# Expert scores kept on the chip: copied where the convolution's diagonals lie, and each half's best 16 searched as the copies come

### What is the reference?

```python
q = (hf @ w_query).reshape(-1, PEER_HEADS, 2, PEER_HALF)
s = jnp.einsum('nhpk,hpmk->nhpm', q, sub_keys)          # 8 heads x 2 halves x 128 scores a row
sv, si = lax.top_k(s, PEER_TOPK)                        # best 16 of each half
comb = (sv[:, :, 0, :, None] + sv[:, :, 1, None, :]).reshape(-1, PEER_HEADS, 256)
cidx = (si[:, :, 0, :, None] * N_KEYS + si[:, :, 1, None, :]).reshape(-1, PEER_HEADS, 256)
fv, fpos = lax.top_k(comb, PEER_TOPK)                   # best 16 of the 256 sums
eid = jnp.take_along_axis(cidx, fpos, axis=-1)
gate = jax.nn.softmax(fv, axis=-1)
a = jnp.einsum('phkd,pd->phk', u_table[ex], hx)         # per block of 128 rows
act = jax.nn.gelu(a, approximate=False) * gx
out = jnp.einsum('phk,phkd->pd', act, v_table[ex])
```

### What was edited?

The scores no longer go to DRAM. ScalarE copies those of block 1 into `s_mem` for all four parts, and those of blocks 2 to SB by turns into two halves of `dring`, the 8-tile buffer in which the convolution's diagonal matrices lie while a group's mixer runs. For these blocks VectorE does the four half searches (`key_tops`) in one step in the slot after the scores, and keeps the best 16 and their indices in `tops` or a piece of `s_mem` until the search of the sums. ScalarE's copy of scores waits until the buffer's last searches are done, and its first diagonals of group 2 until group 1's searches are. The layout changes with it: at most one "s" step a slot, the room of group 2 is 4.6 instead of 4.4 (a sample block's query counts half), searches may begin 1 slot behind the scores instead of 4, and those of block 1 begin at slot 24 instead of 18. In the prologue the parts of blocks 0 and 1 come in another order, and two modulations and two key transposes move ahead. The diff without SyncE's dispatch of the removed transfers:

```diff
@@ -48,7 +48,7 @@
 NG = len(GROUPS)
 GROUP_OF = {b: g for g, bs in enumerate(GROUPS) for b in bs}
 PASSES = [[bs[i:i + 2] for i in range(0, len(bs), 2)] for bs in GROUPS]
-ROOM = [None, 4.8, 4.4]
+ROOM = [None, 4.8, 4.6]
 MAXP = 3 * P
 MAXN = MAXP + S
 W_IN, W_OUT, W_Q = (2, 1, 0), (0, 1), (0, 1, 2, 3)
@@ -86,11 +86,10 @@
-SCORES = [(0, 0), (1, 0), (0, 1), (1, 1), (2, 0), (2, 1), (3, 0), (3, 1)]
+SCORES = [(0, 0), (1, 0), (2, 0), (0, 1), (1, 1), (2, 1), (3, 0), (3, 1)]
 SCORES += [(part, b) for bs in GROUPS[1:] for part in range(PARTS) for b in bs]
 SCORE_NO = {x: i for i, x in enumerate(SCORES)}
-SPILLS = [x for x in SCORES if x[1]]
-SPILL_NO = {x: i for i, x in enumerate(SPILLS)}
 TOPS = [(part, b) for b in range(NB + 1) for part in range(PARTS)]
 TOP_NO = {x: i for i, x in enumerate(TOPS)}
@@ -107,12 +106,17 @@
     return out
+def first_piece(b):
+    return 0 if b < 2 else 2
 def top_steps(todo):
     out = []
     for i, x in enumerate(todo):
         was = todo[i - 1:i]
-        out += [("top", *x, 0)] + [("exp", *w) for w in was] + [("top", *x, 1), ("top", *x, 2)] + [("nrm", *w) for w in was]
+        out += [("top", *x, j) for j in range(first_piece(x[1]), 1)] + [("exp", *w) for w in was]
+        out += [("top", *x, j) for j in range(max(1, first_piece(x[1])), 3)] + [("nrm", *w) for w in was]
         last = [w[1] for w in was if w[0] == PARTS - 1]
         out += [("turn", b) for b in last] + [("top", *x, i) for i in range(3, PIECES)] + [("turned", b) for b in last]
     b = todo[-1][1]
@@ -131,7 +135,7 @@
     out += [("in", g, m, h, c) for m in range(3) for h in range(2) for c in range(G)] + [("box", g)]
     out += [("conv", g, c, i) for c in range(G) for i in range(4)]
     out += [("pool", g, c) for c in range(G)]
-    out += [("mean", g), ("gap", 1), ("centre", g), ("gap", 1), ("square", g), ("gap", 1), ("var", g), ("gap", 1), ("silu", g), ("gap", 1)]
+    out += [("mean", g), ("gap", 2 if g == 1 else 1), ("centre", g), ("gap", 1), ("square", g), ("gap", 1), ("var", g), ("gap", 1), ("silu", g), ("gap", 1)]
     for n, bl in enumerate(PASSES[g]):
         out += [("out", b, n, i, h) for i in range(2) for h in range(2) for b in bl]
         for b in bl:
@@ -159,7 +163,7 @@
     def cost(i):
         if i[0] in COST_BLOCK:
             return COST_BLOCK[i[0]] * sum(rows(b) for b in GROUPS[i[1]]) / P
-        return COST.get(i[0], 0)
+        return COST.get(i[0], 0) / (2 if i[0] == "q" and i[2] == SB else 1)
     def fill(items, at, room):
@@ -168,13 +172,15 @@
             if i[0] == "gap":
                 at = max(at, last + i[1])
                 continue
+            if i[0] == "s":
+                at = max(at, scored.get("last", 0) + 1)
             while load[at] >= (room if at >= NCH else 8):
                 at += 1
             slots[at].append(i)
             load[at] += cost(i)
             last = at
             if i[0] == "s":
-                scored[i[1:]] = at
+                scored[i[1:]] = scored["last"] = at
         return at
     def spread(items, s0, s1):
@@ -184,13 +190,14 @@
             if i[0] == "gap":
                 at = max(at, last + i[1])
                 continue
-            if i[0] == "top" and i[3] == 0 and i[1:3] in scored:
-                at = max(at, scored[i[1:3]] + 4)
+            if i[0] == "top" and i[3] == first_piece(i[2]) and i[1:3] in scored:
+                at = max(at, scored[i[1:3]] + 1)
             last = int(at)
             slots[last].append(i)
             if i[0] == "top":
                 at += max(s1 - at, 1) / n
                 n -= 1
+        return last
     at = 5
     for g in range(1, NG):
@@ -200,9 +207,9 @@
         at = fill(steps, at, ROOM[g])
     spread(top_steps([(part, 0) for part in range(1, PARTS)]), 0, 18)
     slots[5] += [("exp", 0, 0), ("nrm", 0, 0)]
-    for b in range(1, NB):
-        spread(top_steps([(part, b) for part in range(PARTS)]), 18 + 30 * (b - 1), 18 + 30 * b)
-    spread(top_steps([(part, SB) for part in range(PARTS)]), 18 + 30 * LAST, NB * NCH - 3)
+    last = 0
+    for b in range(1, NB + 1):
+        last = spread(top_steps([(part, b) for part in range(PARTS)]), max(last, 24 + 30 * (b - 1)), min(24 + 30 * b, NB * NCH - 3))
     return slots
@@ -211,7 +218,6 @@
           u_table, v_table, g_final, y_prompt, y_sample, pool_prompt, conv_prompt, pool_sample, conv_sample):
     x1_dram = nc.dram_tensor("x1_scratch", [NT, D], F32, kind="Internal").ap()
     h2_dram = nc.dram_tensor("h2_scratch", [NB + 1, P, D], F32, kind="Internal").ap()
-    s_dram = nc.dram_tensor("score_scratch", [NB + 1, PARTS, P, 4 * NKEY], F32, kind="Internal").ap()
     mod_dram = nc.dram_tensor("mod_scratch", [12, P, P], F32, kind="Internal").ap()
     with ExitStack() as ctx:
         def sb(name, shape, dt=F32):
@@ -280,7 +286,7 @@
         st = sb("st", [P, 6])
         qt = sb("qt", [P, 2, 4, P])
         s_mem = sb("s_mem", [P, 4, 4, NKEY])
-        s_sb, s_out = s_mem[:, 0:2], s_mem[:, 2:4]
+        tops = sb("tops", [P, PARTS, 2, 4 * K])
         work = sb("work", [P, 2 * K * K])
         comb, comb_rep, s_rep = work[:, 0:K * K], work[:, K * K:2 * K * K], work[:, K * K:K * K + NKEY]
         hot = work[:, :].rearrange("p (a b c) -> p a b c", a=2, b=K)
@@ -303,6 +309,8 @@
         actt = sb("actt", [P, P])
         XB, XW = 24, 280
+        s_two = dring[:, :, :].rearrange("p (i a) k -> p i a k", i=2)
         act_x = sb("act_x", [P, 2, 4, XW])
         xflat = act_x[:, :, :, :].rearrange("p a j c -> p (a j c)")
@@ -366,8 +374,6 @@
         mod_last = sem("mod_last")
         x1_stored = [sem(f"x1_stored{i}") for i in range(2)]
         h2_stored = [sem(f"h2_stored{i}") for i in range(2)]
-        s_stored = [sem(f"s_stored{i}") for i in range(2)]
-        s_in = [sem(f"s_in{i}") for i in range(2)]
         st_stored, y_stored = sem("st_stored"), sem("y_stored")
         const_ready, csil_ready, ct_ps, ct_ready, par_ps, par_ready, key_ps, key_ready, wp_ready = (
@@ -400,7 +406,19 @@
         def s_at(part, b):
-            return s_sb[:, TOP_NO[part, b] % 2] if b else s0[:, part]
+            return s_two[:, SCORE_NO[part, b] % 2] if b > 1 else s_mem[:, part] if b else s0[:, part]
+        TOP_MEM = {2: 4, 3: 0, 4: 1, 5: 2, 6: 3, 7: 4, SB: 0}
+        def best(part, b):
+            if b < 2:
+                return sv[:, :, :], si[:, :, :]
+            q = TOP_MEM[b]
+            m = tops[:, part] if q == 4 else s_mem[:, q].rearrange("p a m -> p (a m)").rearrange("p (r v k) -> p r v k", r=PARTS, v=2)[:, part]
+            return m[:, 0].rearrange("p (a k) -> p a k", a=4), m[:, 1].bitcast(U32).rearrange("p (a k) -> p a k", a=4)
         def norm_tile(b):
...
@@ -472,24 +489,9 @@
                         transfers[s_ + 2].append(("mod2",))
                 elif kind == "turn2" and step[1] < LAST:
                     transfers[s_ + 1].append(("xr", XNO["x1", step[1]] + 2))
-                elif kind == "s":
-                    transfers[s_ + 1].append(("spill", *step[1:]))
-                    spilled[step[1:]] = s_ + 1
                 elif kind == "state_out":
                     transfers[s_ + 1].append(("state", step[1]))
         transfers[12].append(("mod",))
-        for s_, todo in enumerate(steps):
-            for step in todo:
-                if step[0] == "top":
-                    part, b, i = step[1:]
-                    n = TOP_NO[part, b] + 2
-                    if i == 3 and n < len(TOPS) and n >= PARTS + 2:
-                        at = max(s_ + 1, spilled[TOPS[n]] + 1)
-                        transfers[at].append(("scores", *TOPS[n]))
-                        loaded_at[TOPS[n]] = at
-                    elif i == 0 and n >= PARTS + 4:
-                        assert loaded_at[part, b] < s_, (part, b)
         def tile_source(i):
             t = TILES[i]
@@ -586,18 +588,6 @@
                 for q in range(P // rows(p)):
                     n = rows(p)
                     sp.dma_start(h2[q * n:(q + 1) * n, p % 2], h2_dram[p, 0:n]).then_inc(h2_in, 16)
-            def spill(part, b):
-                n = SPILL_NO[part, b]
-                sp.wait_ge(s_taken, SCORE_NO[part, b] + 1)
-                sp.dma_start(s_dram[b, part], s_out[:, n % 2].rearrange("p a m -> p (a m)")).then_inc(s_stored[n % 2], 16)
-            def scores_load(part, b):
-                i, n = TOP_NO[part, b], SPILL_NO[part, b]
-                sp.wait_ge(s_stored[n % 2], 16 * (n // 2 + 1))
-                if i >= PARTS + 2:
-                    sp.wait_ge(s_used, i - 1)
-                sp.dma_start(s_sb[:, i % 2].rearrange("p a m -> p (a m)"), s_dram[b, part]).then_inc(s_in[i % 2], 16)
             def y_load(b):
                 sp.wait_ge(x1_stored[b % 2], 16 * (b // 2 + 1))
@@ -678,16 +668,6 @@
                     x1_store(1)
                     xr_load(4)
                     xr_load(5)
-                elif i == TILE_NO["q", 0, 3, 1]:
-                    spill(0, 1)
-                elif i == TILE_NO["ada", 10, 0]:
```

(70 more changed lines are left out.)

### Where does the old version spend its time?

The page is one execution under the profiler, slowest core; times in us unless marked ns, Lnnn a source line. Parts: engine busy times, 40 slices in busy tenths (PEclk is TensorE's granted clock), DMA queues, the critical chain, the costliest instruction groups (busy, mean ns, idle before and its releaser), DMA issues.

```text
span 3515.6 us, 30421 instructions
## 1 busy us (share of the span) xinstructions
PE 2227.8 (63%) x9719; PEld 979.6 (28%) x9719; DVE 2135.1 (61%) x4860; ACT 363.3 (10%) x757; POOL 2304.1 (66%) x2229
## 2 busy tenths in 40 slices
PE   7785976587568887765577854545445454444565
PEld 5573532255223443211155521101011111111111
DVE  2487877655766757676755666666666666665301
ACT  2112321010110221100000010000000000000000
POOL 0144557666677777767756777777777777777664
PEclk9997988799779998877688976776676766666798
DMA  8788769999999999999989999999999999999998
GB/s 283 190 299 301 263 218 395 402 374 390 367 395 400 380 365 366 392 392 376 373 344 361 384 392 374 380 356 382 360 375 370 377 367 367 379 361 359 363 368 302
DMA packets 372669, 1251.85 MB, mean 356 GB/s; under 512 B 37879, under 2 KB 41359, under 8 KB 372495
## 3 DMA queue, kind: packets, MB, share of 16 engines
q0 software_dynamic: 304784, 1109.40, 83.3%
q1 hardware_dynamic: 45551, 96.47, 7.8%
q10 hardware_dynamic: 22176, 44.04, 3.4%
HBM read 1228.70 MB, written 21.67 MB: 356 GB/s over the span
## 4 chain that ended last, share of the span: by engine, by line
POOL 34%; PE 24%; DMA 16%; issue 13%; another core or an unknown queue 6%; DVE 4%; ACT 1%; DVEq 1%; SPq 0%; POOLq 0%; ACTq 0%
POOL v_ring L821 18%; POOL u_ring L804 16%; DMA v_ring<-in_v_table_dram,eidt 12%; PE bank L1717 9%; PE bank L1635 5%; PE bank L1553 3%; PE bank L1536 3%; PE bank L1611 2%; DVE u_ring L1355 1%; DMA u_ring<-in_u_table_dram,eid 1%; DMA wring<-in_w_out_dram 1%; DMA wring<-in_w_in_dram 1%; DMA u_ring<-in_v_table_dram,eidt 1%; DMA u_ring<-in_w_ada_dram 0%
## 5 line engine op out<-in xcount | busy, mean ns | idle before, releaser
L1717 PE MATMUL bank<-v_ring,act_x 128*32 128x512 f32 x3984 | 1197.1, 822 | 1010.0 <-DMA v_ring<-in_v_table_dram,eidt 887.4
L1355 DVE CUSTOM_DVE_ANT_0 u_ring<-u_ring,h 128x1024 f32<-128x1024 f32 x1056 | 1280.3, 1225 | 885.9 <-DMA u_ring<-in_u_table_dram,eid 713.3
L821 POOL DMA_INDIRECT v_ring<-in_v_table_dram,eidt x996 | 1092.5, 1097 | 550.2 <-issue 261.9
L804 POOL DMA_INDIRECT u_ring<-in_u_table_dram,eid x1024 | 1102.5, 1077 | 472.3 <-issue 303.5
L1717 PEld LDWEIGHTS bank<-v_ring,act_x 128*32 128x32 f32 x3984 | 267.8, 137 | 1861.4 <-issue 1842.9
L1635 PE MATMUL bank<-hbuf,wring 128*128 128x128 f32 (+1 forms) x1984 | 253.7, 287 | 30.4 <-issue 30.1
L1635 PEld LDWEIGHTS bank<-hbuf,wring 128*128 128x128 f32 x1984 | 242.2, 202 | 62.1 <-issue 62.0
L1553 PE MATMUL bank<-zc,dring 128*128 128x384 f32 x496 | 194.5, 519 | 10.4 <-ACT dring L851 9.6
L1536 PE MATMUL bank<-hbuf,wring 128*128 128x384 f32 (+2 forms) x448 | 151.5, 497 | 17.0 <-DMA wring<-in_w_in_dram 12.8
L1379 DVE TENSOR_TENSOR scratch<-bank,mod 128x512 f32<-128x512 f32 x18 | 11.6, 686 | 192.6 <-remote 154.6
L1611 PE MATMUL bank<-wring,mixt 128*128 128x512 f32 (+1 forms) x256 | 126.4, 646 | 0.0
(11 more groups left out here) (239 smaller groups left out, 1678.9 us busy)
## 6 DMA issues: line engine op xcount, KB each, us to landing
u_ring<-in_u_table_dram,eid POOLq DMA_INDIRECT x1024
wring<-in_w_out_dram ACTq DMA_DIRECT2D x16, 1024.0 KB
wring<-in_w_query_dram ACTq DMA_DIRECT2D x16, 1024.0 KB
v_ring<-in_v_table_dram,eidt POOLq DMA_INDIRECT x996
wring<-in_w_in_dram ACTq DMA_DIRECT2D x10, 1024.0 KB
xr<-in_x_prompt_dram SPq DMA_DIRECT2D x16, 512.0 KB
score_scratch<-s_mem SPq DMA_DIRECT2D x32, 256.0 KB
s_mem<-score_scratch SPq DMA_DIRECT2D x32, 256.0 KB
```

The source lines that it names most:

```text
L804: pool.indirect_dma_start(u_ring[:, n % NU], None, u_table[0], bass.IndirectOffsetOnAxis(ap=col, axis=0)).then_inc(u_in[n % NU], 16)
L821: pool.indirect_dma_start(place, None, v_table[0], bass.IndirectOffsetOnAxis(ap=eidt[:, b % RING, t:t + 1], axis=0)).then_inc(landed, 16)
L1355: dve.tensor_tensor_reduce(u_ring[:, n % NU], u_ring[:, n % NU], h2[:, b % 2], 1.0, 0.0, ALU.mult, ALU.add, dot[:, b % 2, k:k + 1]).then_i ...
L1717: last = pe.matmul(acc[h][j * S:(j + 1) * S, :], act_x[:, i % 2, j, a:a + S], v_place(n)[0][:, h * HALF:(h + 1) * HALF], start=(c == 0), s ...
```

### How long did it take before?

| | |
|---|---|
| median of 3 runs | 3522.95 us (3509.44 to 3530.67) |
| the profiled execution | 3517.4 us, span 3515.6 us |
| TensorE busy | 2227.8 us (63%) |
| VectorE busy | 2135.1 us (61%) |
| GpSimd busy | 2304.1 us (66%) |
| ScalarE busy | 363.3 us (10%) |
| moved by DMA | 1251.85 MB, mean 356 GB/s |
| scores to and from `score_scratch` | 32 stores and 32 loads of 256.0 KB |
| gathers' queue (q0) | 1109.40 MB, 83.3% of the DMA engines' span |
| VectorE's waits for gathered `u` rows | 713.3 us, 312 times |
| GpSimd's waits for a dot product (`u` buffer to come free) | 108.5 us, 33 times, longest 19.1 |
| GpSimd's waits for TensorE's matmul (`v` buffer to come free) | 198.7 us, 119 times |

### What happened to the run time?

The kernel now needs 1.3% more time.

The kernel after takes 3575.52 us (median of 10 runs, 3560.53 to 3583.10), the kernel before 3527.44 us in the same comparison: a ratio of 1.0132, 95% interval 1.0107 to 1.0158. It is 48 us slower, and outside the predicted 3465 to 3522 us.

A forecast was written before the change was run, and what follows sets the result against it. The prediction took DMA traffic to bound the kernel from about 500 to 3300 us. From 3523 us it took 40 us for removed traffic and added 8 us for lumps, giving 3491 us, between 3465 and 3522.

The forecast's parts named there:

- the price of the lumps: VectorE in blocks 2 to 8: later freeing of gather buffers loses 0.3 us a lump, 8 us over 28 lumps.
- strongest way to a slower kernel: Lumps drain six gather buffers, idling DMA 2.5 us each: 70 us cost, 3553 us; slower by over 0.5% had chance 0.11.
- a lump is about 5.9 us: VectorE, blocks 2 to 8: four searches of five operations, about 0.29 us each, take about 5.9 us, 28 times.
- a lump and the dots just fill a slot: VectorE: a lump of 5.9 us and four dot products of 1.3 us just fill a slot of 11.2 us.
- 14.9 MB of removed traffic: Score stores and loads in the DMA-bound stretch from about 500 us: 57 transfers removed, saving 40 us at 375 GB/s.
- the later start of block 1's searches: VectorE's searches of block 1 begin later; taken as neutral, with no time in the sum.
- the prologue's new order: Reordered work in the prologue; taken as neutral, with no time in the sum.

### Why was the prediction wrong?

It forecast 3491 us, by 40 us saved in traffic and 8 us lost to lumps (the four half searches of a part in a row on VectorE), and gave 0.11 to a kernel slower by over 0.5%. The change made it 48 us slower. Two terms of the sum failed: the lumps cost some 50 us, and the traffic was worth about 4.

**The main cause is the price of the lumps, which the prediction had at 0.3 us each, 8 us in all.** The change moves the four half searches of a part into one step right behind the copy of their scores, in the two stretches where the queries run. With each lump left whole but done one slot later, when the scores were already there, the ratio to the kernel before was 1.0078 instead of 1.0132: 19 us, with VectorE's idle time before the 28 lumps down from 34.7 to 2.6 us. With the searches in those same later slots, but one behind each dot product instead of four in a row, and with VectorE as busy (246 against 248 us in the stretch of group 2's queries), it was 0.9990: another 31 us by order alone, 1.1 us a lump. Both together are 50 us, as much as the whole measured loss. The first of the two is a difference between separate comparisons, 7 to 31 us by their intervals; the second was measured within one (27 us by the medians, 3572.64 and 3545.58 us).

**The mechanism was named, and put on the wrong side of the odds.** The prediction's strongest way to a slower kernel was that lumps use up the six gather buffers, with 3553 us; it needed 2.5 us a lump. The trace of the kernel after shows it for the `u` buffers: 40.2 us of GpSimd's waits for a dot product in the 24 slots of group 2's queries and 19.2 us in the 16 of group 1's, none in those slots of before, 2.1 us a lump; for group 2's, a DMA rate of 319 instead of 379 GB/s, and 342 instead of 292 us. It is not the whole path. With whole lumps one slot later GpSimd waited only 10.4 us for a dot product in group 2's slots, but 46.3 us for TensorE to free a `v` buffer; with the searches between the dot products it was 5.3 and 20.6 us. So of the waits that the order took away there 5 us were for `u` buffers and 26 us for `v` buffers, and why TensorE was late with these beside whole lumps stays open. The Trainium skill's "DMA: Bandwidth & Descriptors", in "Anatomy of one DMA — SWDGE (gpsimd) path", says that DMA engines wait for no semaphore and the issuing sequencer does so before dispatch. The trace agrees: while GpSimd waited 3.73 us with a `u` gather, up to 1916.9 us, it issued none of the gathers behind it either.

**The step "a lump is about 5.9 us" was too small.** It counted five operations of 0.29 us a search, which for four searches is 5.8 us. The 28 lumps took 7.5 us on average, as small loads of the match values (0.08 to 0.09 us, three a search) and the drains between dependent steps are in them. The Trainium skill's "Vector Engine (DVE) Microarchitecture Reference", in "The match/index hardware and the swap-based sort pattern", has positions found by a separate pass of a `MATCH_VALUE_LOAD` and a `FIND_INDEX_8`. The trace agrees: there is a load of 0.08 to 0.09 us before each `FIND_INDEX8` of 0.28 us.

**The step "a lump and the dots just fill a slot" left out everything else in the slot.** Four dot products with a search behind each took 4 x 3.06 = 12.2 us, already over the slot's 11.2 us, and on top come the pieces of another part's search and the mixer's steps. From the end of one slot's last dot product to the next dot product the lumps of the kernel after made 11.1 us on average, the waits for the scores among them.

**The step from 14.9 MB of removed traffic, at 375 GB/s, to 40 us was wrong.** With the score transfers cut to one row of 128 the kernel before took 0.9988 of its time (0.9965 to 1.0010): 4 us. A DMA share of 0.98 did not mean that every byte cost its time: in that run the share in slots 160 to 256 was 0.97, and they took as long (1117 us, against 1110 in the trace of before, from a separate comparison). Adding 16.8 MB more to the kernel before did cost 20 us, so this is no rule that traffic is free there. Why taking away and adding differ was not settled; in the run with one row, blocks 1 to 8 also search old scores and so gather other experts, which may hide some microseconds.

**The sum had no term for the layout, and there was a gain in it.** At most one score step a slot and the other rules for placing steps by themselves gave the kernel before 22 us (ratio 0.9937, 0.9908 to 0.9965). If the parts add up, the searches' new places cost about 48 + 22 + 4 = 74 us, of which the order gave back 31 and the later slot 19; the rest, some 24 us, is left in the kernel with the searches between the dot products. It may be the amount of VectorE's work in these slots (246 against 176 us busy in the 24 slots of group 2's queries), but no run parts it from the later start of block 1's searches, which the prediction took as neutral, and the other moves. In those slots GpSimd's gather instructions also took longer, 1.17 against 1.05 us on average (229.87 us for 197 against 201.32 us for 192), which for 192 gathers is 22 us, as much as these slots still take more than before (314 against 292 us); what makes them longer was not tried. That the prologue's new order is neutral held: the first dot product starts at 209 instead of 207 us, that of slot 48 at 735 instead of 733.

### What carries over to other kernels?

When an engine frees the buffers of a stream, look at the longest time in which it frees none, not at its share of busy time: 7.5 us of work in a row cost some 30 us over 28 places that the same work in four parts, between the operations that free, did not. Ahead of removing traffic, price it by a run that removes only the traffic; a DMA share near 1 gives an upper bound, and here nearly all of it was not there to be had. And before a change of several parts is judged, run its parts alone: the layout was worth 22 us by itself, hidden under the loss.

### What did the runs show of the hardware?

- The DMA share is no measure of room: at 0.98 in slots 160 to 256, with 1% less traffic they took as long (1117 against 1110 us, from separate comparisons); 16.8 MB more over the kernel cost 20 us and 16.6 MB less gave 4.
- The gathers of 512 KB are issued in steps of 1.24 us (0.94 us busy and 0.30 us of issue) when nothing holds GpSimd, so eight of them take 9.9 us of a slot of 11.5 us (1105 us for 96 slots). On average they take longer, 1.05 us busy in slots 136 to 160 of the kernel before and 1.17 us with the searches between the dot products, and eight of these with 0.30 us each are 10.8 and 11.8 us (an estimate): GpSimd's own time is close to the DMA engines' as a bound, which the share does not show.

```profile
1907.29 0.94 POOL L797 DMA_INDIRECT v_ring<-in_v_table_dram,eidt  x1 [0.30 <-issue]
1908.53 0.93 POOL L797 DMA_INDIRECT v_ring<-in_v_table_dram,eidt  x1 [0.30 <-issue]
1909.77 0.94 POOL L797 DMA_INDIRECT v_ring<-in_v_table_dram,eidt  x1 [0.31 <-issue]
```

- A search of the best 16 of 128 scores a row takes VectorE 1.9 us (7.5 us for four in a row), of which the five large operations are 1.44 us.
